# Extra expert passes of 32 tokens in four column groups, and the update of H behind the first silu product

## The chip, the core and the metric

The kernel runs on one core of a Trainium2 chip. The core has four compute engines with an instruction queue each, TensorE (PE), VectorE (DVE), ScalarE (ACT) and GpSimd (POOL), and SyncE (SP), which here issues the loads of weights. The metric is the device time of one execution in microseconds; shorter is better.

## The reference

Four residual layers over 256 tokens of width 1024. Each has a token mixer (gated DeltaNet in layers 0 and 3, differential attention in layer 1, a gated MLP in layer 2), a layer norm, a mixture of experts and a second layer norm. The change is in the mixture of experts, which is the same in all layers:

```
def grouped_moe(x, w_router, router_bias, w1, w3, w2):
    t = x.reshape(b * s, d)
    scores = jax.nn.sigmoid((t @ w_router).astype(jnp.float32))
    sel = scores + router_bias.astype(jnp.float32)
    grp_score = jnp.sum(lax.top_k(sel.reshape(-1, N_GROUPS, EXPERTS_PER_GROUP), TOP_K)[0], -1)
    best = jnp.argmax(grp_score, -1)
    in_group = (jnp.arange(N_EXPERTS) // EXPERTS_PER_GROUP)[None, :] == best[:, None]
    _, top_idx = lax.top_k(jnp.where(in_group, sel, -jnp.inf), TOP_K)
    ...
    for e in range(N_EXPERTS):
        h = jax.nn.silu(t @ w1[e]) * (t @ w3[e])
        out = out + gates[:, e:e + 1].astype(t.dtype) * (h @ w2[e])
    return out.reshape(b, s, d)
```

There are 16 experts with an inner width of 512. Each token goes to two of them, so 512 places are shared out, 32 to an expert on the average, but unevenly. All numbers are float32.

## The kernel before

**Tokens of an expert.** The kernel computes an expert only for the tokens that the router gave it. It gathers them with a product: a matrix `sel` of zeros and ones picks up to `CAP` = 64 of the 256 rows. An expert with more tokens gets extra passes: pass `n` takes the tokens at places 64n to 64n + 63. There can be up to three of them (`PASSES` = 4, with the first 64 as pass 0).

**A pair of experts.** `pair(it, lead, ...)` computes two experts, and exists once for each engine. For expert `j` of the pair, TensorE makes the up-projection `up` (L1989): for each of 8 blocks of the width, one product with w1 into partitions 0 to 63 of bank 2 + j and one with w3 into partitions 64 to 127. They are two column groups of the array, with 64 columns each. ScalarE makes the silu (L952), VectorE the product of silu and w3 half (L1507). Then `turn` (L1999) transposes the result, ScalarE copies it (L967), `down` (L2007) multiplies with w2, ScalarE copies the output (L977), and `scatter` (L2033) of the next pair gives it back to the token rows. VectorE adds that to H (L1473).

**Extra passes.** Behind the up-projection of each expert stands, on TensorE, ScalarE and VectorE alike, a test `counted[j] > CAP` (L2092 on TensorE), in it a loop over `n` (L2093), and in it a test whether pass `n` is needed (L2094). The count comes from the data, so all of this is in the program and is jumped over where it isn't needed. VectorE makes the selection `m_selg` and copies the columns of x into `m_x` (L1489, L1494) ahead of its product for the expert. TensorE makes `up` into bank 5, ScalarE the silu (L958), VectorE the product (L1522). TensorE transposes the selection (L1996) and h (L1999), ScalarE copies both (L960), TensorE makes `down` into bank 7, ScalarE copies (L962), TensorE scatters into banks 4 to 7 (L2116), and VectorE adds them to H (L1526). A semaphore, `baton`, is handed on at each step, so no step overlaps the next.

**The stage.** Of a layer's eight pairs, the first is the lead pair. While it runs, VectorE works out where the tokens of the other experts go, TensorE gathers all of them at once (`compact`, L2043), and VectorE writes H for the second residual: `H = XH * gB + bB` (L1461, L1465), the normalized rows times the gain plus the shift, four operations on 128 x 1024 numbers. On VectorE this stands behind the tables and ahead of the lead pair's first silu product. TensorE needs that product at block 7 of the second up-projection, which waits for bank 2. Pairs 1 to 3 and 4 to 6 are two turns of one loop, `pe.Fori(0, 2)` (L2138 is its branch), whose body holds three pairs; the eighth pair stands behind it.

**Weights.** An expert has w1, w3 and w2 of 2 MB each. SyncE issues the loads in order: w1 and w3 into a ring of six slots (L472), w2 into `w_slot` for even experts and into a part of `work` for odd ones (L475). Each waits for `weights_read`, which TensorE raises when it has read a slot: at the head of the second up-projection, of the first `turn`, of the second `down`, and of the next pair. An extra pass needs its expert's weights too, so it stands ahead of the release.

## Time and profile before

| | us |
|---|---|
| median of 3 runs | 1929.92 |
| lowest and highest | 1926.3, 1935.45 |
| the profiled execution | 1932.07 |
| its span | 1930.3 |
| TensorE busy (91% of the span) | 1756.9 |
| VectorE busy (35%) | 683.1 |
| ScalarE busy (24%) | 456.9 |

The span is what the profiler saw from the first to the last instruction; the execution's own time is 1.8 us more. A MATMUL row of the profile is one record; a float32 product is two of them, with two LDWEIGHTS (PEld).
### The profile page before, as it was taken

How to read it: one execution, taken by the hardware profiler on the slowest of the kernel's cores; microseconds unless marked ns; L12 is line 12 of the kernel's file. 1: busy time of each engine (PE TensorE's matmuls, PEld its weight loads, DVE VectorE, ACT ScalarE, POOL GpSimd, SP SyncE). 2: the span in 40 equal slices, each digit the busy share in tenths (PEclk: the TensorE clock that was granted, in tenths of full speed). 3: DMA queues.
4: the chain of work that ended last, by engine and by line, in shares of the span. 5: the costliest groups of instructions: out<-in, count | busy, mean ns of one | idle time of the engine just before them, and what ended most of it. 6: DMA issues, size and time to landing. Idle time of an engine off the chain costs nothing. (4 is left out here: it accounts for less than half of the span.)

```text
span 1930.3 us, 24276 instructions
## 1 busy us (share of the span) xinstructions
PE 1756.9 (91%) x8962; PEld 894.9 (46%) x8963; DVE 683.1 (35%) x1391; ACT 456.9 (24%) x894; POOL 149.1 (8%) x113
## 2 busy tenths in 40 slices
PE   8998979989897899899899988897989988899987
PEld 7867643333574443333244544332348757433332
DVE  3444462222425542222312226221243444532223
ACT  2664211111214111111111101111123834111111
POOL 1024100000300100000020100000030131100000
PEclk9999989999998899999999998898999999899999
DMA  9521168999932557679964236699993320579995
GB/s 336 188 95 46 50 273 359 428 428 423 338 131 87 196 231 311 243 304 429 406 248 168 109 158 283 261 410 395 427 357 131 131 88 2 196 299 427 428 428 204
DMA packets 84085, 504.47 MB, mean 261 GB/s; under 512 B 8259, under 2 KB 16500, under 8 KB 59132
## 3 DMA queue, kind: packets, MB, share of 16 engines
q1 hardware_dynamic: 72944, 488.65, 63.2%
q10 hardware_dynamic: 11020, 14.07, 2.2%
q8 instruction: 93, 1.52, 0.3%
q14 instruction: 28, 0.23, 0.0%
HBM read 501.64 MB, written 1.06 MB: 260 GB/s over the span
## 5 line engine op out<-in xcount | busy, mean ns | idle before, releaser
L1989 PE MATMUL bank<-ring,work 128*64 128x512 f32 x2176 | 476.9, 595 | 15.1 <-issue 10.4
L1989 PEld LDWEIGHTS bank<-ring,work 128*64 128x64 f32 x2176 | 156.4, 138 | 327.7 <-issue 319.0
L1507 DVE TENSOR_TENSOR work<-bank,work 64x512 f32<-64x512 f32 x64 | 67.9, 1062 | 539.2 <-ACT work L952 539.1
L1653 PE MATMUL bank<-HT,ring 128*128 128x256 f32 x1024 | 231.8, 387 | 0.0
L1653 PEld LDWEIGHTS bank<-HT,ring 128*128 128x128 f32 x1024 | 198.6, 194 | 37.2 <-issue 10.2
L1661 PE MATMUL bank<-ring,HT 128*128 128x512 f32 x448 | 197.4, 600 | 0.0
L2007 PE MATMUL bank<-w_slot,work 128*64 128x512 f32 x544 | 132.5, 632 | 18.6 <-DMA w_slot<-in_e_w 17.0
L952 ACT ACTIVATE work<-bank 64x512 f32<-64x512 f32 x64 | 37.7, 589 | 425.7 <-PE bank L1989 425.7
L1661 PEld LDWEIGHTS bank<-ring,HT 128*128 128x128 f32 x448 | 85.2, 193 | 103.6 <-issue 103.6
L2033 PE MATMUL bank<-work 128*128 128x512 f32 x256 | 121.4, 618 | 11.1 <-ACT work L977 6.0
L2007 PE MATMUL bank<-work 128*64 128x512 f32 x544 | 125.6, 604 | 5.6 <-DMA work<-in_e_w 4.0
L977 ACT ACTIVATE work<-bank 64x512 f32<-64x512 f32 x128 | 75.8, 592 | 202.9 <-PE bank L2007 202.2
L574 POOL TENSOR_SCALAR gB<-gB 128x1024 f32<-128x1024 f32 x7 | 20.8, 2967 | 1223.0 <-DMA bB<-in_ln_ffn_b 897.7
L1144 DVE SCALAR_TENSOR_TENSOR work<-bank,convcols,work 128x255 f32<-128x255 f32 x144 | 69.1, 481 | 103.6 <-ACT work L763 100.2
L1473 DVE TENSOR_TENSOR H<-bank,H 128x512 f32<-128x512 f32 x128 | 83.4, 685 | 40.6 <-PE bank L2033 39.0
L1686 PE MATMUL bank<-ring,work 128*128 128x512 f32 x192 | 85.8, 606 | 0.0
L2007 PEld LDWEIGHTS bank<-work 128*64 128x64 f32 x544 | 39.3, 139 | 85.7 <-issue 75.6
L2007 PEld LDWEIGHTS bank<-w_slot,work 128*64 128x64 f32 x544 | 38.3, 144 | 85.6 <-issue 83.9
L2033 PEld LDWEIGHTS bank<-work 128*128 128x128 f32 x256 | 47.1, 194 | 64.4 <-issue 62.7
L1686 PEld LDWEIGHTS bank<-ring,work 128*128 128x128 f32 x192 | 36.8, 194 | 45.0 <-issue 45.0
L1950 PE MATMUL bank<-ring,work 128*128 128x512 f32 x128 | 55.2, 593 | 1.3 <-DVE work L1338 1.3
L2043 PE MATMUL bank<-HT,work 128*128 128x512 f32 x128 | 56.0, 595 | 0.0
(294 smaller groups left out, 1583.4 us busy)
## 6 DMA issues: line engine op xcount, KB each, us to landing
ring<-in_e_w SPq DMA_DIRECT2D x128, 2048.0 KB, 14.3
w_slot<-in_e_w SPq DMA_DIRECT2D x32, 2048.0 KB, 14.5
work<-in_e_w SPq DMA_DIRECT2D x32, 2048.0 KB, 16.5
ring<-in_a_w_in SPq DMA_DIRECT2D x15, 2048.0 KB, 20.1
ring<-in_c_w_in SPq DMA_DIRECT2D x8, 2048.0 KB, 23.8
ring<-in_b_w_in SPq DMA_DIRECT2D x6, 2048.0 KB, 24.6
ring<-in_a_w_out SPq DMA_DIRECT2D x4, 2048.0 KB, 8.5
ring<-in_c_w_out SPq DMA_DIRECT2D x4, 2048.0 KB, 7.7
```

The lines of the kernel that those rows point to most:

```text
L977: ins = a(y_[CAP * j:CAP * (j + 1), nh * 512:(nh + 1) * 512], bank[b][nh * CAP:(nh + 1) * CAP, :], ACT.Copy)
L1144: ins = v.scalar_tensor_tensor(dst[:, back:SEQ], ps[:, 0:SEQ - back], convcols[:, j, col:col + 1], dst[:, back:SEQ], ALU.mult, ALU.add)
L1473: v.tensor_tensor(part(b), bank[b][:, :], part(b), ALU.add).then_inc(drained[b], 1)
L1507: v.tensor_tensor(by_m(h_[j]), bank[b][CAP:, :], sil[j][CAP:, :], ALU.mult).then_inc(drained[b], 1)
L1653: ins = mm(dst[:, 0:SEQ], wt[:, k, n * P:(n + 1) * P], HT[:, k, :], start=k == 0, stop=k == KC - 1)
L1661: ins = mm(dst[:, :], HT[:, k, tt * P:(tt + 1) * P], wt[:, k, :], start=k == 0, stop=k == KC - 1)
L1686: ins = mm(ps[:, :], turned(h, tt), wts[nh][:, h, :], start=h == 0, stop=h == HEADS - 1)
L1950: ins = mm(pss[tt][:, :], uT[:, k, tt * P:(tt + 1) * P], wts[k // 8][:, k % 8, :], start=k == 0, stop=k == 15)
L1989: ins = mm(bank[b][lo:lo + CAP, :], x[:, k, :], wt[:, k, :], start=k == 0, stop=k == KC - 1, skip_group_check=True)
L2007: ins = mm(bank[b][nh * CAP:(nh + 1) * CAP, :], h[:, m, :], w2[:, m, nh * 512:(nh + 1) * 512], start=m == 0, stop=m == 3, skip_group_check ...
L2033: mm(bank[b][:, :], selgT[:, tt * P:(tt + 1) * P], y_[:, nh * 512:(nh + 1) * 512], start=True, stop=True).then_inc(filled[b], 1)
L2043: ins = mm(ps[:, :], XH[:, tt, k * P:(k + 1) * P], sel_all[:, tt, :], start=tt == 0, stop=tt == TT - 1)
```

## The change

Two edits, in `experts` of all three engines.

First, extra passes take 32 tokens (`Q`): pass `n` takes places 32(n + 1) to 32(n + 1) + 31. `PASSES` becomes 1 + (256 - 64) / 32 = 7. `narrow_up` splits the 512 columns of w1 and of w3 in halves of 256 and writes four column groups of 32: 32 products with 256 columns each in place of 16 with 512. `narrow_turn` brings the two halves of h under one another by products with parts of the identity: 8 of them in place of 4 transposes. `narrow_down` writes four column groups too, two for each half of the output, of which one sums even and one odd blocks of the inner width. The selection `m_selg` holds its 32 columns four times over, so that the scatter sums these halves. The shifted places move from `placed` into `work`, and there are six instead of three of them (L1419).

Second, the four operations on H become `update_h()`, which VectorE runs behind the lead pair's first silu product; the selection of that expert's extra passes goes behind it as well.

```diff
+PASSES = 1 + (SEQ - CAP) // Q
...
+        m_sel, m_x = view(6144, TT, Q), view(6208, KC, Q)
+        m_place = view(6464, TT, PASSES * (E + 2))
...
-                                with act.If(counted[j] > n * CAP):
+                                with act.If(counted[j] > n * Q + Q):
...
-                                    a(m_sil[CAP:, :], bank[5][0:CAP, :], ACT.Silu).then_inc(baton, 1)
+                                    a(m_sil[CAP:, 0:SEQ], bank[5][0:CAP, 0:SEQ], ACT.Silu).then_inc(baton, 1)
...
-                                    a(m_turned, bank[6][:, :], ACT.Copy).then_inc(baton, 1)
+                                    a(m_turned[:, 0:SEQ + P], bank[6][:, 0:SEQ + P], ACT.Copy).then_inc(baton, 1)
...
                     for j in range(2):
                         b = 2 + j
-                        with dve.If(counted[j] > CAP):
-                            over_sel(it, j, 1)
+                        if not (lead and j == 0):
+                            with dve.If(counted[j] > CAP):
+                                over_sel(it, j, 1)
                         dve.wait_ge(silu_h, it * 2 + (E * i + j + 1))
                         v.tensor_tensor(by_m(h_[j]), bank[b][CAP:, :], sil[j][CAP:, :], ALU.mult).then_inc(drained[b], 1)
+                        if lead and j == 0:
+                            update_h()
+                            with dve.If(counted[j] > CAP):
+                                over_sel(it, j, 1)
...
+                def narrow_up(b, x, w1, w3):
+
+                    for k in range(KC):
+                        for g in range(4):
+                            ins = mm(bank[b][Q * g:Q * (g + 1), 0:SEQ], x[:, k, :], (w1, w3)[g // 2][:, k, g % 2 * SEQ:(g % 2 + 1) * SEQ],
+                                     start=k == 0, stop=k == KC - 1, skip_group_check=True)
+                    return ins
+
+                def narrow_turn(b):
+
+                    for tt in range(TT):
+                        tr(bank[b][:, tt * P:(tt + 1) * P], m_selg[:, tt, :], ident)
+                    for m in range(4):
+                        for half in range(2):
+                            ins = mm(bank[b][CAP * half:CAP * (half + 1), SEQ + Q * m:SEQ + Q * (m + 1)], m_h[CAP:, CAP * m:CAP * (m + 1)],
+                                     ident[CAP:, CAP + Q * half:CAP + Q * (half + 1)], start=True, stop=True, skip_group_check=True)
+                    return ins
+
+                def narrow_down(b, w2):
+
+                    h = m_turned[:, SEQ:SEQ + P].rearrange("p (m c) -> p m c", m=4)
+                    for m in range(4):
+                        for nh in range(2):
+                            g = 2 * nh + m % 2
+                            ins = mm(bank[b][Q * g:Q * (g + 1), :], h[:, m, :], w2[:, m, nh * 512:(nh + 1) * 512],
+                                     start=m < 2, stop=m >= 2, skip_group_check=True)
+                    return ins
...
-                                    up(5, m_x, w1, w3)[1].then_inc(baton, 1)
+                                    narrow_up(5, m_x, w1, w3).then_inc(baton, 1)
                                     pe.wait_ge(baton, b0 + (more + 4))
-                                    turn(6, [m_selg[:, tt, :] for tt in range(TT)], m_h)[1].then_inc(baton, 1)
+                                    narrow_turn(6).then_inc(baton, 1)
                                     pe.wait_ge(baton, b0 + (more + 6))
                                     w2 = down_weights(j)
-                                    down(7, m_turned[:, SEQ:].rearrange("p (m c) -> p m c", m=4), w2)[1].then_inc(baton, 1)
+                                    narrow_down(7, w2).then_inc(baton, 1)
```

TensorE, one extra pass in the loop over three pairs, before (the branch L2094 is at the row ahead; names are those of the buffers, with `work` for `m_x` and `m_turned`, `gB` for `m_selg` and `m_y`, `HT` for `m_h`):

```order
L2096 ISA
L2061 REGISTER_ALU
L2099 REGISTER_ALU
L1989 MATMUL bank<-ring,work 64x512 x16
L2107 REGISTER_ALU
L1996 MATMUL bank<-consts_sb,gB 128x128 x2
L1999 MATMUL bank<-consts_sb,HT 128x64 x4
L2109 REGISTER_ALU
L2073 ISA
L2007 MATMUL bank<-w_slot,work 64x512 x8
L2112 REGISTER_ALU
L2116 MATMUL bank<-gB,work 128x512 x4
```

And now, with the lines of the changed kernel (L2012 is `narrow_up`, L2019 and L2022 `narrow_turn`, L2032 `narrow_down`):

```order
L2129 ISA
L2094 REGISTER_ALU
L2132 REGISTER_ALU
L2012 MATMUL bank<-ring,work 32x256 x32
L2140 REGISTER_ALU
L2019 MATMUL bank<-consts_sb,gB 128x128 x2
L2022 MATMUL bank<-consts_sb,HT 64x32 x8
L2142 REGISTER_ALU
L2106 ISA
L2032 MATMUL bank<-w_slot,work 32x512 x8
L2145 REGISTER_ALU
L2149 MATMUL bank<-gB,work 128x512 x4
```

The steps keep their places; the products in them are twice as many at half the size in two of three.

VectorE, the lead pair, before:

```order
L1452 SCALAR_TENSOR_TENSOR HT<-HT,work 128x512
L1461 TENSOR_TENSOR H<-work,gB 128x8x128 x2
L1465 TENSOR_TENSOR H<-H,bB 128x1024 x2
L1481 TENSOR_LOAD counts
L1481 ISA x2
L1481 TENSOR_LOAD counts
L1481 ISA x2
L1504 COMPARE_AND_BRANCH
L1489 TENSOR_SCALAR gB<-consts_sb,placed 128x128
```

And now:

```order
L1483 ISA x2
L1510 TENSOR_TENSOR work<-bank,work 64x128x4
L1463 TENSOR_TENSOR H<-work,gB 128x8x128 x2
L1467 TENSOR_TENSOR H<-H,bB 128x1024 x2
L1513 COMPARE_AND_BRANCH
L1491 TENSOR_SCALAR gB<-consts_sb,work,placed 128x128
```

The four operations on H have moved from ahead of the lead pair's first silu product (L1507, now L1510) to behind it, and the test for its extra passes with them.

## Rows read from the trace of the kernel before

**Rows 1.** The page, part 1: busy time (share of the span) and instructions.
```profile
PE 1756.9 (91%) x8962; PEld 894.9 (46%) x8963; DVE 683.1 (35%) x1391; ACT 456.9 (24%) x894; POOL 149.1 (8%) x113
```

**Rows 2.** Windows, layer 1's experts: length, busy by engine, PEclk, DMA share, GB/s.
```profile
671.00:958.00 287.00, 267.01 (x1152) 99.49 (x1152) 90.13 (x174) 45.65 (x80) 0.00 (x0) 0.97 0.78 320
```

**Rows 3.** Timeline, first extra pass: start, length, engine, line, count, idle before.
```profile
740.85 0.33 SPq L475 DMA_DIRECT2D w_slot<-in_e_w  x1
...
743.23 13.90 PE L1989 MATMUL bank<-ring,work 128*64 128x512 f32 x64
...
757.18 0.59 ACT L958 ACTIVATE work<-bank 64x512 f32<-64x512 f32 x1 [6.28 <-PE bank L1989]
757.80 1.03 DVE L1522 TENSOR_TENSOR HT<-bank,work 64x512 f32<-64x512 f32 x1 [5.34 <-ACT work L958]
...
760.49 3.65 PE L2007 MATMUL bank<-w_slot,work 128*64 128x512 f32 x16 [0.78 <-ACT work L960]
...
764.84 1.99 PE L2116 MATMUL bank<-gB,work 64*128 64x512 f32 x8 [0.69 <-ACT gB L962]
...
767.10 13.95 PE L1989 MATMUL bank<-ring,work 128*64 128x512 f32 x64 [0.28 <-issue]
```

**Rows 4.** Timeline, then windows: the router's product of layer 0.
```profile
249.00 1.73 PE L1959 MATMUL bank<-HT,wr 128*32 128x256 f32 x16
...
249.00:250.40 1.40, 1.40 (x17) 0.77 (x16) 0.73 (x2) 1.38 (x3) 0.00 (x0) 0.51 0.99 421
```

**Rows 5.** Timeline, layer 0's mixer: short products with 64 columns.
```profile
167.76 1.15 PE L1751 MATMUL bank<-consts_sb,HT 64*64 64x64 f32 x32 [1.48 <-DVE HT L1233]
```

**Rows 6.** Windows, behind the third pass of layer 1.
```profile
817.60:832.80 15.20, 11.71 (x48) 3.81 (x46) 2.48 (x4) 1.78 (x3) 0.00 (x0) 0.89 0.00 0
```

**Rows 7.** Source lines L2093 (764 to 768 us) and L2118, TensorE's sequencer: min/median/max ns.
```profile
L2093 PEldq COMPARE_BRANCH  x3: 86/224/248, 765.0 to 766.7; - x3
...
L2118 PEldq ALU_OP  x4: 32/32/32, 764.9 to 1238.3; - x4
```

**Rows 8.** Timelines of TensorE: products within and behind the later passes.
```profile
793.69 5.08 PE L2033 MATMUL bank<-work 128*128 128x512 f32 x8 [2.54 <-DVE H L1526]
...
823.28 5.35 PE L2007 MATMUL bank<-w_slot,work 128*64 128x512 f32 x16 [0.78 <-ACT work L960]
...
1231.17 6.45 PE L2007 MATMUL bank<-work 128*64 128x512 f32 x16 [0.77 <-ACT work L960]
```

**Rows 9.** Timeline, layer 1's lead pair.
```profile
687.93 3.98 DVE L1461 TENSOR_TENSOR H<-work,gB 128x1024 f32<-128x1024 f32 x2
...
688.30 0.59 ACT L952 ACTIVATE work<-bank 64x512 f32<-64x512 f32 x1 [10.90 <-PE bank L1989]
...
691.95 2.36 DVE L1465 TENSOR_TENSOR H<-H,bB 128x1024 f32<-128x1024 f32 x2
...
694.34 1.03 DVE L1507 TENSOR_TENSOR work<-bank,work 64x512 f32<-64x512 f32 x1
...
695.43 1.08 PE L1989 MATMUL bank<-ring,work 128*64 128x512 f32 x4 [1.17 <-DVE work L1507]
```

**Rows 10.** Page; loop branch; layer 2's loop; DMA of 1302:1395, and of 378:466 us.
```profile
q8 instruction: 93, 1.52, 0.3%
...
L2138 PEldq COMPARE_BRANCH  x8: 76/142/6144, 374.3 to 1883.6; - x8
...
1316.26 16.87 PE L1989 MATMUL bank<-ring,work 128*64 128x512 f32 x64 [9.88 <-issue]
...
q8 instruction: 10, 0.16, 0.7%
...
q1 hardware_dynamic: 2588, 37.68, 100.6%
```

**Rows 11.** Waits of TensorE, 370 to 493 us, then 850 to 960 us.
```profile
PE bank L2007 <- DMA w_slot<-in_e_w: 7.9, 3, 2.8
...
PE bank L2007 <- DMA w_slot<-in_e_w: 1.2, 1, 1.2
```

More of the change, by code:

```diff
@@ L1991, in up, with turn @@
                     return head, ins
[L1993 to L1996 removed]
+                def turn(b, h):
                     for m in range(4):
```

52 lines of the change are left out of this document (24 added, 28 removed).

## The prediction

> **What bounds the kernel now.** I read the page first: TensorE is busy for 91% of the span [rows 1], so what shortens TensorE's path is worth its full length, unless the weights then become the limit. The second view is the stretch of an expert stage: in layer 1 it is 287 us long, 267 of them TensorE, with the DMA engines at 0.78 [rows 2]. So DMA has to be weighed in every term. The third is the timeline of one extra pass [rows 3]: here TensorE runs alone, and each of its short steps waits for ScalarE and VectorE and is waited for. There are four such passes. Evaluating the reference's router gives 73, 67 and 75 tokens for three experts of layer 1 and 65 for one of layer 2, all others at most 64, and L2118, the last instruction of a pass, ran four times [rows 7]. All four counts are at most 96, so each stays one pass with 32 rows too.
>
> **The work of a pass.** One MATMUL of the up-projection streams 512 columns; two column groups run beside each other, and 64 records take 13.90 us [rows 3], that is 32 rounds of 0.43 us, of which 16 are the pass's: 6.9 us. The new one has 64 records of 256 columns in four groups. The same form stands in the router's product L1959: 16 records in 1.73 us at a granted clock of 0.51, the 1.2 GHz level [rows 4]. With a tail of about 0.4 this is four rounds of 0.43 us at half the clock, so four groups do run at once; two at a time would have taken over 3.4 us. At 2.4 GHz a round is 0.21 us, and 16 rounds are 3.4 us: -3.5 us. The down-projection goes from 8 to 4 rounds of 0.43 us: -1.7. The silu (0.59) and the product (1.03) get half their columns: together between 0 and -0.8, I take -0.6, since most of such a time follows the columns; the copy of the turned columns has 384 instead of 512: -0.1. The turning of h becomes 8 products with the identity, 16 records in place of 4; 32 short records took 1.15 us [rows 5], so +0.3 (0 to 0.6). A pass does 5.6 us less, four 22.3 us. DMA doesn't take any of it: behind each of the three passes of layer 1 it stands still, as for all of 817.6 to 832.8, since slots are released behind the pass [rows 6], and only then runs on; loads and products move forward together. The one weight that comes near is w_slot for the first pass: issued at 740.85 into a full queue, read at 760.49, and then wanted some 5 us earlier [rows 3]. Were it late, that pass would lose up to 1 us.
>
> **More turns of the loop.** PASSES grows from 4 to 7, and a counted expert walks through all of them. TensorE's sequencer has two empty turns behind a pass; three tests of the loop and two skips lie within 765.0 to 766.7, 0.81 us a turn [rows 7]. They are hidden now: the next product starts 0.27 us behind L2116. Three more turns are 2.4 us, with no cover left. For two passes the next work is the second expert's up-projection: +2.4 each. For the other two TensorE waits 2.54 us for VectorE's additions anyway [rows 8]: +0.5 each. Sum: +5.8 us. ScalarE's and VectorE's own empty turns end before they are next wanted.
>
> **H behind the product.** In the lead pair the silu ends at 688.9, but VectorE's queue has L1461 and L1465 first (3.98 and 2.36 us), the product comes at 694.34, and TensorE stops 1.17 us for it [rows 9]. Moved ahead, the product ends at 690.0 and nothing waits. Then H is late: 690.0 + 6.35 = 696.3, where the second product now starts at 697.2 and would like 696.0. This delays nothing on TensorE, which has 14 us of compacting ahead. The released loads also go out 1.17 us sooner. Three more of the small operations that shift the places, 0.1 us each, fit into VectorE's wait for the gathered rows. Four stages: -4.7 us.
>
> **What TensorE's code costs.** In a non-lead pass there are 52 products and 2 transposes instead of 28 and 6; a product is two LDWEIGHTS and two MATMUL (L1989 counts 2176 for 1088), so a pass has 212 instead of 124 of them. The loop over three pairs has 1586 instructions now and 2114 then, counted in the built program. Code comes by its own queue in 16 KB packets of 256 instructions. There were 93 packets, nine more than the program has blocks: during the loop's second turn in layer 0 none came, in layer 2 ten [rows 10]. By position, the loop body touches 7 blocks in layers 0, 1 and 3, but 8 in layer 2; with one block read ahead this is 8 that stay and 9 that don't. There the branch back took 6.14 us (the largest of L2138, median 0.14), a second block was missing right behind it, TensorE was idle 9.88 us, and the clock fell, so that 13.90 us of products took 16.87: 12.9 us in all [rows 10]. The new body touches 9 or more blocks in every layer, so every branch back will miss. Positions put only one missing block there: 6.1 us, of which the some 40 instructions that TensorE holds ahead (40 x 0.107 = 4.3 us, less what the head of the loop needs) cover a part. From 9.88 less 6.1 I get 3.9 us idle and 1.6 for the clock, 5.5. Layer 2: 5.5 - 12.9 = -7.4. In layer 0 TensorE waits 7.9 us for w_slot alone behind that point [rows 11], and as long in layer 3, which takes the 5.5 up: 0. In layer 1 it is 1.2 us for w_slot [rows 11] and as much for the other expert's weights: 5.5 - 2.4 = +3.1. Further, a skipped pass is now a jump of 227 instead of 139 instructions, in the lead pair 291 instead of 203, more than a block. By position this skips a block that was never asked for in the lead of layers 0 and 1, and lands near a block's end in layer 2's lead and twice in layer 1. At 6.1 us a block less the cover, these are 2.4, 2.3, 1.9, 1.6 and 1.7: +10 (0 to 16).
>
> [...]
>
> **Clock.** Three of the four passes have products at the lower level in them or behind them: 5.35 and 6.45 us instead of 3.65, and 5.08 instead of 3.7 [rows 8]; with one more in layer 2, 7.6 us in all. The new passes are idle as long but shorter; I take +1 (-4 to +8).
>
> **Sum.** -22.3 + 5.8 - 4.7 - 7.4 + 3.1 + 10 + 1 = -14.5 us. The profiled execution took 1932.07 us, 2.1 above the median 1929.92; it would take 1917.6, and the median, from which the same is taken, 1915.4.
>
> **Rivals.** (1) The code never waits more than now: layer 2 keeps its 12.9, and the rest is -22.3 + 5.8 - 4.7 = -21.2, 1908.7 us. For it: seven branches back cost nothing. Against: none of them had a body of over 8 blocks. (2) A block takes a little longer than 6.1 us. The cover is a threshold at 4 us: above it every tenth counts at each of some dozen long jumps, in layers 1 and 2 without cover by DMA; at 7.2 us I get +14 on top, 1929. In layer 2 the second block took about 6.6 from when it could be asked for. (3) The column groups run in pairs: the 5.2 us of up and down aren't saved, and four passes give back 20.7: 1936.1, slower than before. It decides if x, one tile for four groups, has to be loaded for one after the other; L1959, whose groups each have a tile of their own, speaks against it. (4) The clock is at 1.2 GHz through each pass: its 8.7 us of products double, less the 1.9 each that it costs now: +27, 1943. It needs a fall already at the start of the pass, and in none of the four is it there now.
>
> **Chances.** Forecast 0.54 (1910 to 1922), (1) 0.19, (2) 0.14, (3) 0.06, (4) 0.07. A measurement of this kernel tells 0.5%, 9.6 us, from no change. Faster by more (below 1920.3): most of the forecast and all of (1), 0.63. Within: the rest of it and (2) and (3), 0.30. Slower: 0.07. The range of 8 in 10 goes from below (1) to (2): 1903 to 1931.
>
> **What would show it.** The narrow up-projection as 64 records in 3.6 us; a wait of some 2.7 us behind the passes with a second expert to come; the product of the lead pair at 689 instead of 694.3 and no wait of L1989 for it; the branch back at about 6 us in four layers, and some 20 more packets of code; waits for weights in layers 0 and 3 that shrink. Wrong it would be if the narrow records took 0.4 us a round, if no branch took over 1 us, or if layers 0 and 3, which DMA paces, got much shorter.

## The result

The kernel after took 1920.83 us, the median of 6 runs (1918.22 to 1922.42), beside 1930.63 us for the kernel before (6 runs, 1926.30 to 1937.05). The ratio is 0.9946, with a 95% interval of 0.9928 to 0.9964: faster, by about 10 us. That is 0.54%, just over what such a measurement tells from no change. The forecast was 1915.4, with a range of 1903 to 1931. The sign was right, the gain was two thirds of what was forecast, and the terms of the sum were off by more than the total shows: their errors partly cancelled.

The page's busy row of the kernel after, and the window of layer 1's experts that answers to [rows 2]:

```profile
PE 1748.8 (91%) x9138; PEld 900.6 (47%) x9139; DVE 682.8 (36%) x1403; ACT 455.6 (24%) x894; POOL 148.8 (8%) x113
...
671.00:958.00 287.00, 258.25 (x1284) 98.33 (x1284) 90.98 (x183) 44.69 (x80) 0.00 (x0) 0.95 0.80 329
```

TensorE is still busy for 91%, 8.1 us less than in [rows 1]. In layer 1's window it works 8.8 us less; the DMA engines stand at 0.80, not 0.78. The 0.95 ahead of it is PEclk, the mean granted clock as a share of the full one. No run shows a frequency: what the forecast calls 1.2 GHz is the granted clock of 0.51 in [rows 4], and its 2.4 GHz is 1.00, as in the kernel before over the up-projection at 743.30 to 757.10.

To see where the gain lies I measured each expert stage from the start of TensorE's first up-projection record to the start of its last scatter record, in every profile of this study. The last column is the time of the profiled execution less the median of its kernel. In us:

| kernel | layer 0 | layer 1 | layer 2 | layer 3 | profiled less median |
|---|---|---|---|---|---|
| before | 230.5 | 276.8 | 254.6 | 231.3 | +1.4 |
| after | 230.9 | 275.3 | 244.5 | 231.5 | +1.6 |
| h_alone | 229.1 | 276.7 | 252.1 | 229.6 | +1.5 |
| passes_alone | 231.9 | 281.4 | 249.9 | 234.1 | +3.6 |
| three_turns | 231.2 | 272.7 | 241.7 | 231.2 | +7.7 |
| counted_turns | 231.3 | 261.8 | 240.9 | 232.9 | +0.4 |
| counted_unrolled | 232.0 | 256.1 | 239.6 | 233.0 | -4.2 |
| short_at0 | 230.8 | 264.1 | 239.2 | 229.0 | -4.9 |
| short_counted | 230.4 | 259.2 | 239.3 | 228.8 | -0.2 |
| before_at0 | 230.3 | 277.2 | 246.7 | 229.9 | +6.2 |
| wide_long | 245.7 | 305.0 | 267.1 | 246.5 | +1.5 |
| wide_long88 | 233.1 | 286.0 | 254.9 | 237.6 | +3.3 |
| hint | 230.2 | 282.9 | 251.0 | 230.9 | +12.0 |
| counted_hint | 234.2 | 269.6 | 243.1 | 231.8 | +1.9 |

From before to after layer 2 gains 10.1 us and layer 1, which has three of the four passes, only 1.5. The stages of layers 0 and 3 do not move, and the parts between the stages take 1.3 us more. Sum: 9.7, the difference of the two spans (1930.3 and 1920.6).

One profile is one execution. Ahead of the first expert stage nothing differs between before and before_at0, yet TensorE was busy there for 238.8 us in the one profile and 244.6 in the other. So a difference of a stage by 1 or 2 us says little unless its rows say where it comes from, and the profiles of three_turns, before_at0 and above all hint are of executions well above their medians.

### The profile page after: what moved, and what is told of

Read it like the earlier page. It is cut to its first block and busy times, and to the rows that moved or that the text cites. A ratio compares the mean times of both kernels' runs of the same rounds, so it can differ in the third digit from the quotient of the medians.

```text
span 1920.6 us, 24784 instructions
## 1 busy us (share of the span) xinstructions
PE 1748.8 (91%) x9138; PEld 900.6 (47%) x9139; DVE 682.8 (36%) x1403; ACT 455.6 (24%) x894; POOL 148.8 (8%) x113
## 5 line engine op out<-in xcount | busy, mean ns | idle before, releaser
L1996 PE MATMUL bank<-ring,work 128*64 128x512 f32 x2048 | 459.0, 607 | 21.7 <-issue 21.7
L1996 PEld LDWEIGHTS bank<-ring,work 128*64 128x64 f32 x2048 | 150.2, 140 | 323.2 <-issue 322.0
L1510 DVE TENSOR_TENSOR work<-bank,work 64x512 f32<-64x512 f32 x64 | 68.2, 1065 | 545.5 <-ACT work L953 545.3
L1660 PE MATMUL bank<-HT,ring 128*128 128x256 f32 x1024 | 229.0, 383 | 0.0
L2066 PE MATMUL bank<-work 128*128 128x512 f32 x256 | 123.4, 627 | 6.7 <-ACT work L978 6.0
L2040 PE MATMUL bank<-w_slot,work 128*64 128x512 f32 x512 | 120.2, 612 | 9.3 <-DMA w_slot<-in_e_w 9.3
L2040 PE MATMUL bank<-work 128*64 128x512 f32 x512 | 115.5, 593 | 3.5 <-DMA work<-in_e_w 3.5
L2066 PEld LDWEIGHTS bank<-work 128*128 128x128 f32 x256 | 47.7, 196 | 61.5 <-issue 59.9
L2076 PE MATMUL bank<-HT,work 128*128 128x512 f32 x128 | 57.7, 610 | 0.0
## 6 DMA issues: line engine op xcount, KB each, us to landing
work<-in_e_w SPq DMA_DIRECT2D x32, 2048.0 KB, 16.3
ring<-in_a_w_in SPq DMA_DIRECT2D x15, 2048.0 KB, 20.1
ring<-in_c_w_in SPq DMA_DIRECT2D x8, 2048.0 KB, 21.9
```

Source lines behind the costliest of these rows:

```text
L1510: v.tensor_tensor(by_m(h_[j]), bank[b][CAP:, :], sil[j][CAP:, :], ALU.mult).then_inc(drained[b], 1)
L1660: ins = mm(dst[:, 0:SEQ], wt[:, k, n * P:(n + 1) * P], HT[:, k, :], start=k == 0, stop=k == KC - 1)
L1996: ins = mm(bank[b][lo:lo + CAP, :], x[:, k, :], wt[:, k, :], start=k == 0, stop=k == KC - 1, skip_group_check=True)
L2040: ins = mm(bank[b][nh * CAP:(nh + 1) * CAP, :], h[:, m, :], w2[:, m, nh * 512:(nh + 1) * 512], start=m == 0, stop=m == 3, skip_group_check ...
L2066: mm(bank[b][:, :], selgT[:, tt * P:(tt + 1) * P], y_[:, nh * 512:(nh + 1) * 512], start=True, stop=True).then_inc(filled[b], 1)
L2076: ins = mm(ps[:, :], XH[:, tt, k * P:(k + 1) * P], sel_all[:, tt, :], start=tt == 0, stop=tt == TT - 1)
```

## The profile after, by the forecast's steps

The first extra pass, TensorE's timeline (start, length, engine, line, count, idle before and what ended it). It answers to [rows 3].

```profile
748.00 7.04 PE L1996 MATMUL bank<-ring,work 128*64 128x512 f32 x32
754.97 3.66 PE L2012 MATMUL bank<-ring,work 128*32 128x256 f32 x64
759.76 0.44 PE L2019 MATMUL bank<-consts_sb,gB 128*128 128x128 f32 x2 [1.13 <-DVE HT L1529]
760.13 0.65 PE L2022 MATMUL bank<-consts_sb,HT 64*64 64x32 f32 x16
761.46 1.92 PE L2032 MATMUL bank<-w_slot,work 128*32 128x512 f32 x16 [0.68 <-ACT work L961]
764.10 1.99 PE L2149 MATMUL bank<-gB,work 64*128 64x512 f32 x8 [0.71 <-ACT gB L963]
768.71 8.78 PE L1996 MATMUL bank<-ring,work 128*64 128x512 f32 x32 [2.63 <-issue]
```

The narrow up-projection is 64 records in 3.66 us, the down-projection 16 in 1.92 instead of 3.65, the turning 0.65 instead of 0.46. So the four column groups run at once. The last row is the price of the turns: TensorE stands 2.63 us behind the pass where it stood 0.28, and the 32 records that follow take 8.78 us, where 32 of the same form take 7.04 in the first row.

The lead pair of layer 1, all engines, then TensorE alone; [rows 9] is the same place:

```profile
689.16 0.59 ACT L953 ACTIVATE work<-bank 64x512 f32<-64x512 f32 x1 [10.28 <-PE bank L1996]
...
689.78 1.07 DVE L1510 TENSOR_TENSOR work<-bank,work 64x512 f32<-64x512 f32 x1 [0.91 <-ACT work L953]
...
690.88 3.98 DVE L1463 TENSOR_TENSOR H<-work,gB 128x1024 f32<-128x1024 f32 x2
...
697.51 0.46 PE L2004 MATMUL bank<-consts_sb,work 64*128 64x64 f32 x4 [1.54 <-issue]
```

The product (L1510) comes at 689.78, directly behind the silu, and H behind it at 690.88. TensorE's stop of 1.17 us for the product is gone. In its place is a stop of 1.54 us "<-issue" before the turning of h, L2004: the sequencer was at a skip for 5.92 us (691.54 to 697.46) and handed no instruction on.

The next rows are, in this order, the page's count of code packets; all executions of the branch at the end of the loop over pairs (L2171) and of the tests of a pass (L2125), with min/median/max in ns; and what TensorE did behind three of them. They answer to [rows 10].

```profile
q8 instruction: 138, 2.26, 0.5%
...
L2171 PEldq COMPARE_BRANCH  x8: 76/3002/6396, 373.4 to 1874.0; - x8
...
L2125 PEldq COMPARE_BRANCH  x64: 75/424/6218, 268.8 to 1886.9; - x64
...
1303.45 16.67 PE L1996 MATMUL bank<-ring,work 128*64 128x512 f32 x64 [3.85 <-issue]
...
846.82 15.65 PE L1996 MATMUL bank<-ring,work 128*64 128x512 f32 x64 [3.64 <-issue]
864.00 0.46 PE L2004 MATMUL bank<-consts_sb,work 64*128 64x64 f32 x4 [1.53 <-issue]
...
864.50 5.39 PE L2066 MATMUL bank<-work 128*128 128x512 f32 x8
```

Four of the eight branches back now take 5.9 to 6.4 us (those taken, one in a layer; the other four fall through), and the longest test, which skips a pass, 6.2 us. Behind the branch back TensorE stood 3.85 us in layer 2, where it had been 9.88, and 3.64 in layer 1, where it had been nothing. The 64 records behind it take 16.67 and 15.65 us instead of 13.90. The third stop, 1.53 us at a skip, also has its slow work behind it: the scatter L2066 takes 5.39 us, where eight records take 3.70 elsewhere. The same at the first skip of layer 1's loop and in layer 2's lead pair, where compaction (L2076) takes 15.67 us instead of 14.00:

```profile
734.88 0.46 PE L2004 MATMUL bank<-consts_sb,work 64*128 64x64 f32 x4 [1.83 <-issue]
735.37 5.39 PE L2066 MATMUL bank<-work 128*128 128x512 f32 x8
...
1185.45 0.21 PE L2004 MATMUL bank<-consts_sb,work 64*128 64x64 f32 x1 [1.58 <-issue]
1185.68 15.67 PE L2076 MATMUL bank<-HT,work 128*128 128x512 f32 x32
```

TensorE's work goes on while its sequencer stands at such a branch. The windows start with the branch, and end where the array stops: first the branch back of layer 2 in the kernel before, then the lead pair's skip, the first skip of the loop and the branch back in layer 1 of the kernel after, and its branch back in layer 2. They answer to the forecast's "some 40 instructions" and its 4.3 us.

```profile
1302.03:1306.37 4.34, 4.34 (x22) 1.18 (x18) 0.00 (x0) 1.19 (x2) 0.00 (x0) 1.00 1.00 419
...
691.54:695.95 4.41, 4.41 (x22) 1.27 (x18) 4.38 (x3) 0.00 (x0) 0.00 (x0) 1.00 0.88 353
728.60:733.03 4.43, 4.43 (x22) 1.28 (x18) 0.00 (x0) 0.00 (x0) 0.00 (x0) 1.00 0.89 344
838.84:843.17 4.33, 4.33 (x22) 1.17 (x18) 0.00 (x0) 1.19 (x2) 0.00 (x0) 1.00 0.99 420
...
1295.26:1299.59 4.33, 4.33 (x22) 1.18 (x18) 0.00 (x0) 1.19 (x2) 0.00 (x0) 1.00 1.00 424
```

In each of the five, 22 MATMUL and 18 LDWEIGHTS records run in 4.33 to 4.43 us: the forecast's 40 instructions, and the cover that its figures for the jumps and the branch back rest on.

The blocks can be counted ahead of layer 0's experts. Both rows are of the kernel before, from 0 to 255 us, the window and TensorE's code packets:

```profile
0.00:255.00 255.00, 231.54 (x1878) 175.49 (x1879) 107.54 (x237) 111.09 (x214) 49.32 (x51) 0.96 0.45 155
...
q8 instruction: 15, 0.25, 0.4%
```

These are 3757 MATMUL and LDWEIGHTS records in 15 packets, 250 in one, with the sequencer's own instructions on top; and 1.52 MB in 93 packets [rows 10] are 16.3 KB each. That fits the forecast's 256 instructions in 16 KB. At blocks of 256 the loop of 1586 instructions is 6.2 blocks and touches 7 or 8, the one of 2114 is 8.3 and touches 9 or more. The forecast had each branch back miss there, and all four did (5.92 to 6.40 us).

## Experiments: the two edits apart

The edit of **h_alone** is the second half of the diff shown above, on the kernel before; **passes_alone** is the first half.

> The kernel before with the second edit alone: VectorE updates H behind the first product of the lead pair. My forecast gave this edit four times the 1.17 us for which TensorE waits for that product, 4.7 us, so it expects 1925.9 beside 1930.6. The rival, which the trace of the kernel after suggests: in layers 0 and 3 TensorE waits for weights later in the same stage, and takes the 1.17 us up there. Then only layers 1 and 2 gain, 2.3 us, and the kernel takes 1928.3.

Measured: 1927.29 us, ratio 0.9984 (0.9966 to 1.0003). Its interval holds both theories' times, 1925.9 and 1928.3, and no change at all. The waits decide it. These are TensorE's for weights in layer 0's experts:

```profile
PE bank L2013 <- DMA w_slot<-in_e_w: 7.9, 3, 2.8
...
PE bank L2013 <- DMA work<-in_e_w: 1.2, 1, 1.2
```

The kernel before has 7.9 and 1.2 us in the same place, and 1.1 for the product, which is gone here. In layer 3 the waits for weights are 9.2 us in place of 9.6. So no later wait takes the 1.17 us up, and the rival is out: the stop is saved in all four layers. Layers 0, 2 and 3 are 1.4 to 2.5 us shorter. In layer 1 the stop is gone too, but TensorE is busy for 1.1 us more, since the down-projections of the first two passes took 6.58 and 5.11 us, where both took 3.65 before, though the passes are the same; the granted clock was 0.55 and 0.71 over them. Which pass meets the lower clock changes from one profile to the next.

> The kernel after with H updated ahead of the product again, so the passes of 32 tokens alone. By my sum this is 4.7 us slower than the kernel after (1925.5); by the rival of the run before it 2.3 us (1923.1). If the two edits meet somewhere (the product's 5 us earlier also lets something else go earlier), the two single gains will not add up to the 9.8 us of both.

Measured: 1934.12 us, ratio 1.0012 (0.9992 to 1.0033). Both theories fail: the passes alone show no gain. The third sentence of the expectation is what happened: the edits are not additive, -3.1 and +2.3 us by the ratios, and together -10.4. What the one does for the other stands in two places of TensorE's timeline, the lead pairs of layers 1 and 2:

```profile
696.30 1.08 PE L1990 MATMUL bank<-ring,work 128*64 128x512 f32 x4 [1.16 <-DVE work L1508]
702.62 0.69 PE L1998 MATMUL bank<-consts_sb,work 64*128 64x64 f32 x4 [5.24 <-issue]
...
1190.05 1.08 PE L1990 MATMUL bank<-ring,work 128*64 128x512 f32 x4 [1.16 <-DVE work L1508]
1191.06 0.40 PE L1998 MATMUL bank<-consts_sb,work 64*128 64x64 f32 x3
1196.73 0.26 PE L1998 MATMUL bank<-consts_sb,work 64*128 64x64 f32 x1 [5.28 <-issue]
```

The stop for the product (1.16, L1990) is there as before. Behind it stands a second stop for code of 5.24 and 5.28 us, where the kernel after has 1.54 and 1.58. In layer 1 it is the skip over the second expert's pass. The sequencer spends about the same time on it in both kernels, 5.92 us in after and 6.25 here, but it comes to it at 691.54 there and at 696.31 here, just as the product lets the last four records go (696.30). The wait for the product sits in the second expert's up-projection, ahead of its last records, and the sequencer does not get past it. So the skip starts only when the product is there, with 1.08 us of work left on the array to cover it, where after had 4.4. In layer 2 no branch of the lead pair is long. The stop stands between the third and the fourth record of L1998, as it does in after (L2004 x1), so I take it for a block of code whose first instruction is there; it comes as much too late. Moving H is worth 1.17 us where no code is missing, and 1.17 + 3.7 where a skip misses. Two such places are 9.7 us of the 12.7 (0.66% of 1930, and known to some 5 us) between passes_alone and after.

## Experiments: what the length of the code costs

**wide_long** and **wide_long88** are the kernel before, with this behind each pass on TensorE (43 products in the first, 42 in its lead pair, and 22 in the second):

```
    pe.reg_add(steps_done, steps_done, PASS_STEPS + more)
+   with pe.If(counted[j] > SEQ - 1):
+       for _ in range(22):
+           mm(bank[7][0:Q, 0:Q], ident[:, 0:Q], ident[:, 0:Q], start=True, stop=True)
```

> The kernel before, wide passes and all, with each of the 40 bodies of a pass made as long as in the kernel after (88 instructions of TensorE more), by products in a branch that is not taken. Nothing that runs is changed but the distances that jumps cover. My theory of code that comes in blocks of 256 instructions: the branch back in layer 2 costs 6.6 us instead of 12.9, in layer 1 3 us more than the weights' waits cover, five long jumps 1.5 to 3.3 us each as in the kernel after, in sum 4.9 us slower than before (1935.5), with branches back of about 6 us in all four layers. The rival: the longer code costs nothing, and the waits in the kernel after come from what its passes do: 1930.6, with the branches back as they were.

Measured: 2003.47 us, ratio 1.0378 (1.0341 to 1.0415). A product is four instructions, so 43 of them made each pass 172 longer, not the 88 that the expectation says. A skip was then 311 instructions and more, over more than a block wherever it started. The tests of a pass and the code packets of this kernel:

```profile
L2092 PEldq COMPARE_BRANCH  x64: 77/2990/7125, 268.1 to 1969.6; - x64
...
q8 instruction: 161, 2.64, 0.5%
```

Half of the 64 tests now take some 3 us or more, 25 of them 5.9 to 7.1, and 73 us were lost on code of which nothing but four tests was executed. It is the strongest sign that the waits are for code. Of the 60 skips in after, 52 of them over 227 instructions and 8 over 291, 46 took under 0.5 us; of the 60 here, all over more than 256, it is 12. That fits the blocks of 256 of the forecast; no run varies the length more finely. The run with half the dose follows.

> The kernel before with each of the 40 bodies of a pass longer by 22 products of TensorE in a branch that is not taken, 88 instructions, so that jumps cover the distances of the kernel after (in wide_long there were 43 products, 172 instructions, so every skip went over more than a block). Nothing else is changed. My theory, code in blocks of 256 instructions of which a far jump skips one, with the waits of TensorE that passes_alone shows at its branches: lead pairs of layers 1 and 2, 5.2 and 5.3 us; pairs 1 and 4 of layer 1, 2.7 and 1.5; branch back in layer 1, 3.6 more than the weights' waits cover; in layer 2, 6.2 in place of 12.9: 11.6 us slower than before, 1941.9, with 138 packets of code. The rival: the passes of 32 themselves bring these waits about (their steps or their clock), and the longer code is free: 1930.3.

Measured: 1948.57 us, ratio 1.0080 (1.0051 to 1.0109), that is 15.5 us slower (9.9 to 21.1); the 11.6 expected lie in it. The rows are the branch back and the lead pair of layer 2:

```profile
L2141 PEldq COMPARE_BRANCH  x8: 76/3130/6522, 374.8 to 1898.9; - x8
...
1195.16 1.08 PE L1989 MATMUL bank<-ring,work 128*64 128x512 f32 x4 [1.17 <-DVE work L1507]
1201.12 0.69 PE L1999 MATMUL bank<-consts_sb,work 64*128 64x64 f32 x4 [4.88 <-issue]
```

The packets are 138 as in the kernel after, the branches back take 6.5 us and less, and layer 2's lead stands 4.88 us at its skip, behind the wait for the product as in passes_alone. In layer 1's lead there was no stop this time, against the expectation, and layer 3, for which it had nothing, is 6.3 us longer. That the total agrees is partly luck; I take it that which skips miss depends on where each starts in its block. So in the kernel before, code as long as that of after costs some 15 us, with the passes and their work unchanged but for the four tests. The rival, that the passes' own steps bring the waits about, is out.

**before_at0** is the kernel before with one argument more:

```
- with pe.Fori(0, 2) as it:
+ with nc.Fori(0, 2, engines=[pe.engine], head_slot={pe.engine: 0}) as it:
```

> The kernel before with TensorE's loop over three pairs placed so that its first instruction is the first of a block of 256, in all four layers; unused slots lie ahead of it. Nothing else is changed. The body of 1586 instructions then touches 7 blocks in every layer, where in layer 2 it touched 8. My theory: the branch back in layer 2 is free as in the others, the stop of 9.88 us and the slower 13.90 us of products behind it go, 12.9 us in all: 1917.3. The new position can cost up to 3 us at the entry of the loop. The rival: the number of blocks is not what counts, the long stop in layer 2 has another cause (a fetch that meets weights' transfers, for one): it stays, 1930.2.

Measured: 1925.72 us, ratio 0.9976 (0.9958 to 0.9994), a gain of 4.6 us. The branches of the loop's line (its entry and its end), and TensorE's waits for weights in layer 2's experts:

```profile
L2138 PEldq COMPARE_BRANCH  x12: 76/225/397, 303.7 to 1883.7; - x12
...
PE bank L2007 <- DMA w_slot<-in_e_w: 5.0, 2, 2.6
...
PE bank L2007 <- DMA work<-in_e_w: 1.2, 1, 1.2
```

The mechanism holds: no branch takes more than 0.4 us, where one took 6.14 [rows 10]. The price does not. Layer 2's stage is 7.9 us shorter, not 12.9, since TensorE now waits 6.2 us for w_slot and work, for which it did not wait before. The stop had given the weights time to come in. The profile as a whole is as long as that of before (1930.1 us), since it lost 5.5 us ahead of layer 0's experts, where the kernels are alike.

**short_at0** keeps TensorE's body of a pass only where it is used, and places the loop as before_at0 does; it leaves out the passes of all other experts:

```
+ if (d, j) in ((1, 1), (2, 0), (2, 1), (3, 0)):
      with pe.If(counted[j] > CAP):
...
+ with nc.Fori(0, 2, engines=[pe.engine], head_slot={pe.engine: 0}) as it:
```

> The kernel after with TensorE's code of a pass kept only in the four places of a layer's program where this input takes one (first pair of the loop, second expert; second pair, both; third pair, first), and the loop's first instruction at the start of a block. It leaves out the passes of all other experts, which have at most 64 tokens here, so what runs is the same as in the kernel after. The loop body is 1658 instructions, under 7 blocks of 256. My theory: no branch and no skip waits for code any more. In layer 1 the stops of 1.54, 1.84, 1.53 and 3.64 us go, with them the slower 1.7, 1.7 and 1.75 us behind three of them, less 2.4 us that the weights then ask for: 11.3. In layer 2 1.58 and 3.85 us and the slower 1.67 and 2.8, 9.9 us, of which the weights take some 5 back, as in before_at0. Layers 0 and 3 gain nothing. In all 16 us less than the kernel after: 1904.5. The rival, by which the waits come from the passes' own steps and not from the length of the code: 1920.8.

Measured: 1906.80 us, ratio 0.9884 (0.9861 to 0.9907), against 0.9946 for after. The branches of the loop's line (four at its entry, eight at its end), the tests of a pass, TensorE behind the loop's entry in layer 2, and its waits from layer 0's experts to the end:

```profile
L2172 PEldq COMPARE_BRANCH  x12: 76/228/3521, 296.8 to 1853.6; - x12
...
L2126 PEldq COMPARE_BRANCH  x32: 68/213/2658, 310.4 to 1830.5; - x32
...
1193.46 13.95 PE L1996 MATMUL bank<-ring,work 128*64 128x512 f32 x64 [1.27 <-issue]
...
PE bank L2040 <- DMA w_slot<-in_e_w: 21.9, 9, 2.8
...
PE bank L1996 <- issue: 6.6, 3, 2.8
```

Layer 1's stage is 11.2 us shorter than in after (expected 11.3), layer 2's 5.3 (expected 4.9). One stop of TensorE in the four stages still goes with a long branch: the one of 3.5 us, at the loop's entry in layer 2, ends at 1191.4, the instructions of the loop's head follow it, and the array stands 1.27 us. The rest of "issue" in that line are the empty turns behind two passes. The waits for w_slot have risen to 21.9 us, from 9.3 in after. So the length of the code cost the new kernel 12 us by the ratios (0.62%, known to some 6 us), more than the whole gain that was left of it. The two stages show 16.5, but this profile is of an execution 4.9 us below its median, and that of after of one 1.6 above.

The loop body here has 1658 instructions and spans 7 blocks of 256. The branch back, which goes to the first of the seven, took 0.21 to 0.23 us in all four layers, as in before_at0 (0.22): the first block was still in place.

## Experiments: the empty turns

**three_turns** is after with `Fori(1, 4)` in place of `Fori(1, PASSES)` on the three engines. **counted_turns** ends the loop at the passes needed, on all three engines:

```
- with pe.Fori(1, PASSES) as n:
-     with pe.If(counted[j] > n * Q + Q):
+ with pe.Fori(1, pe.snap(((counted[j] + (Q - 1)) >> 5) - 1)) as n:
```

> The kernel after with the loop over extra passes bounded at three turns on all three engines, as before, in place of six. It leaves out passes for experts of over 160 tokens, which this input does not have, so the same work runs and the code has the same length. My theory: three empty turns at 0.81 us are whole at the two passes with a second expert to come and 0.5 us at the two others, 5.8 us less than the kernel after: 1915.0. With the clock, which stands at its lower level in the first products behind such a pause (8.78 instead of 7.04 us), up to 3.5 us more: 1911.5. The rival: the pause behind a pass is the wait for code (a skip over the rest of the loop), not the turns; then nothing changes.

Measured: 1914.02 us, ratio 0.9903 (0.9870 to 0.9937). The median stands between two groups, three runs at 1909.8 to 1910.1 and three at 1917.9 to 1921.7, so the whole time settles little; the rows below do.

> The kernel after with the loop over extra passes ended at the number of passes that the expert needs, worked out of its count, on all three engines: no empty turn is left, and the test inside the turn goes. Everything is computed. three_turns, which still has two empty turns, was 6.8 us below the kernel after by the medians. My theory: two empty turns were hidden in the kernel before and are so here, so this is the same again, 1914.0, less up to 1 us for the tests. The rival: with the shorter passes they are no longer hidden, and the two turns give back up to 1.6 us at the two passes with a second expert to come and 0.5 us at the others, 4.2 us more: 1909.8. A changed position of the code can move either by some us.

Measured: 1910.56 us, ratio 0.9884 (0.9859 to 0.9909). The end of the first pass in three_turns, then the start and the end of the same pass in counted_turns:

```profile
769.94 1.99 PE L2149 MATMUL bank<-gB,work 64*128 64x512 f32 x8 [0.71 <-ACT gB L963]
772.16 7.09 PE L1996 MATMUL bank<-ring,work 128*64 128x512 f32 x32 [0.23 <-issue]
...
742.81 7.04 PE L1994 MATMUL bank<-ring,work 128*64 128x512 f32 x32
...
758.90 1.99 PE L2146 MATMUL bank<-gB,work 64*128 64x512 f32 x8 [0.71 <-ACT gB L962]
760.81 5.37 PE L1994 MATMUL bank<-ring,work 128*64 128x512 f32 x24
```

With two empty turns TensorE stands 0.23 us behind the pass, as in the kernel before; with five, 2.63. Three turns are 2.40 us, or 0.80 each, against 0.81 from [rows 7]. The slow products behind the pass are gone with the pause (7.09 us for 32 records). Without empty turns the whole pass is 18.00 us (742.81 to 760.81), against 23.87 before: 5.9 less, against the 5.6 of the forecast. The two turns that were hidden are still hidden but for 0.2 us. So the time of counted_turns is the rival's, but not for the rival's reason. By the ratios it is 3.7 us better than three_turns, which their intervals do not tell from nothing; in the profiles layer 1 is 10.9 us shorter. Most of that lies at the skips: at the first of layer 1's loop three_turns stands 2.92 us, and its next scatter takes 6.54 us in place of 3.70, where counted_turns has no stop at all. Its bodies are shorter, so every skip is at another place in its block.

**short_counted** joins short_at0 and counted_turns.

> short_at0 and the counted turns of counted_turns together; the same passes are left out as in short_at0. If what the length of the code costs and what the empty turns cost are separate, this takes what counted_turns and short_at0 save, less the waits for code that counted_turns had already lost by its other positions (some 4 us in layers 1 and 2): 1904.5 - 10.2 + 4, 1898. If the weights are the limit by then in layers 1 and 2 as they are in 0 and 3, less comes out: above 1902.

Measured: 1898.08 us, ratio 0.9843 (0.9818 to 0.9867), as expected from the single effects, within the some 5 us to which each is known. That fits two separate costs. It is the shortest time of this study, and it leaves out passes that another input may need.

## Experiments: code that comes in time

Measured: 1922.67 us, ratio 0.9940 (0.9917 to 0.9963), no better than after. **counted_hint** adds the same instruction ahead of each expert's up-projection, for the skip.

> counted_turns with the target of a branch announced ahead: at the top of the loop over pairs for the branch at its end, and ahead of each expert's up-projection for the skip over its passes. Everything is computed. My theory: the stops of 4.4 and 4.0 us at the branch back in layers 1 and 2 go, and the skips with it; the stop at the loop's exit that the run named hint showed instead (4.37 and 2.79 us) comes back in part. I expect 3 us less than counted_turns, 1907.5. The rival, by hint, where the time did not change: what the announcements save at one place they cost at another, 1910.6 or a little more for the 48 instructions added.

Measured: 1916.35 us, ratio 0.9937 (0.9913 to 0.9961), worse than counted_turns. From hint: the announcement, the branch back, and TensorE behind the loop's end in layer 1. From counted_hint, the branch back:

```profile
L2171 PEldq BRANCH_PREFETCH_HINT  x8: 45/48/55, 296.2 to 1796.1; - x8
...
L2171 PEldq COMPARE_BRANCH  x8: 89/226/3568, 372.0 to 1885.3; - x8
...
931.02 5.52 PE L1996 MATMUL bank<-ring,work 128*64 128x512 f32 x14 [4.37 <-issue]
...
L2180 PEldq COMPARE_BRANCH  x8: 81/3012/6468, 377.3 to 1869.6; - x8
```

An announcement works: in hint the longest branch back is 3.6 us, in layer 0, and in layers 1 and 2 it takes 0.36 us and does not stop TensorE. But the loop's last turn announces a branch that is not taken, and TensorE then stands 4.37 us in the eighth pair, at a place where after has no stop. No wait is seen there; that it is for the code behind the loop is my reading. The skips in layer 1 stopped TensorE longer than in after too (2.15, 3.26 and 2.29 us for 1.54, 1.83 and 1.53), and in layer 2 it waited 6.0 us for w_slot. This is the profile 12 us above its median, so how much of each is the announcement's doing stays open. With the skips announced too, the branch back is at 6.5 us again, as if the last announcement had taken the place of the first; that is an inference from these rows, no run separates it.

**counted_unrolled** needs no branch back: TensorE's loop over pairs is written out.

```
- with pe.Fori(0, 2) as it:
+ for it in range(2):
```

> counted_turns with TensorE's six pairs of an expert stage written out one behind the other instead of two turns of a loop over three. Everything is computed; the program grows by 8,193 instructions in the built program. My theory, by which a straight run of code is fetched ahead in time and only a branch back to blocks that are gone stops TensorE: the stops of 4.43 and 4.02 us in layers 1 and 2 go with the slower products behind them (1.7 and 2.6), and the weights ask for some 2.4 and 4 of it: 6 us less than counted_turns, 1904.5, with no stop of over 3 us in any of the four stages outside of weights. Each skip has a new position, which can cost up to 4 us at stops of 1.5 to 2 us. The rival: so much more code has to be read anyhow and competes with the weights, so nothing is gained: 1910.6 or more.

Measured: 1908.08 us, ratio 0.9883 (0.9850 to 0.9916). Layer 1 at the place where the loop turned in counted_turns, and the same place here; then the tests of a pass:

```profile
827.03 3.60 PE L2038 MATMUL bank<-work 128*64 128x512 f32 x16
835.06 16.20 PE L1994 MATMUL bank<-ring,work 128*64 128x512 f32 x64 [4.43 <-issue]
...
826.67 3.60 PE L2038 MATMUL bank<-work 128*64 128x512 f32 x16
830.11 13.90 PE L1994 MATMUL bank<-ring,work 128*64 128x512 f32 x64
...
L2123 PEldq COMPARE_BRANCH  x64: 70/392/6781, 269.3 to 1868.5; - x64
```

The stop of 4.43 us and the slow products behind it (16.20 instead of 13.90) are gone. Layer 1's stage is 5.7 us shorter than in counted_turns, layer 2's 1.3: there the waits for weights rose from 1.8 to 6.7 us and took the rest. The program is longer by some 8,200 instructions, yet 129 packets of code were read, fewer than the 138 of counted_turns, which would fit straight code that is read once. By the whole time the step is too small to be told (0.9883 and 0.9884). Both kernels compute everything and beat before and after: 1.2% below before.

## Why the prediction was near, and where it was not

- **The work of a pass** (-5.6 us) held: -5.6 in three_turns and -5.9 in counted_turns. Rival 3, groups in pairs, is out (3.66 us for 64 records).
- **The turns** (+5.8) were right for the two passes with a second expert to come (+2.35 and +2.20). The other two cost nothing at all: from the last records of the pass to the next scatter it is 4.94 us before and 4.95 after, as TensorE waited there for VectorE anyway.
- **The clock** (+1) is the term that was set too high. Added up over the four passes, from the main up-projection to the first work behind, the kernel after is shorter by 3.2, 5.2, 3.3 and 8.4 us, 20.1 with turns and clock in it, where the sum had 22.3 - 5.8 - 1 = 15.5. The turns are 1.2 us of the difference, the rest is work that ran at the lower level before and no longer does, more than fell to it anew. This difference is known to some 3 us only: over the same stretches the other profiles with passes of 64 lie between 3.0 us below and 1.4 above before, and those with passes of 32 and six turns between 1.6 below and 1.6 above after. In layer 2 the down-projection went from 6.45 us [rows 8], at a granted clock of 0.56, to 1.92.
- **H behind the product** (-4.7) held: the stop is gone in four layers, 1.15 to 1.17 us each, and by h_alone no wait for weights grew for it. What the forecast missed is that moving H also covers the skip in the lead pair, 3.7 us each in layers 1 and 2. It had that cover in its figures for the jumps (2.3 and 1.9) without saying whose it was, so the term looks like a sum of its own and is not one: without it the passes gain nothing.
- **The branch back** held in layer 1: 3.64 + 1.75 us against 5.5, and the weights' waits of 2.4 us went as said. In layer 2 the gain was 6.2 for 7.4 (3.85 + 2.77 stay). There the forecast gave nothing back to the weights, and TensorE now waits 2.2 us for them late in that stage. In layers 0 and 3, where the forecast had 0, TensorE stops 4.35 and 4.76 us, the waits for weights fall by 4.0 us each (9.1 to 5.1, 9.6 to 5.6), and TensorE is busy for 1.2 and 0.5 us more. That is +2.8 us in all, most of which the 2.3 us of the moved H hide, so that the stages stand still. Further, of the eight executions of the branch in [rows 10] only four go back, so three, not seven, came without a stop: less evidence for rival 1 than the forecast counted. Its "8 that stay", with one block read ahead, is an estimate that no run tells from 7: a branch back over 7 touched blocks took 0.21 to 0.23 us (before but for layer 2, before_at0, short_at0), over 8 it took 6.14 and 6.76 (layer 2 in before and h_alone), over 9 or more 5.9 to 6.5 (after, passes_alone, three_turns).
- **The long jumps** (+10) came to 11.5, by other parts. The stops were 1.54, 1.83, 1.53 and 1.58 us, less than forecast, and none in layer 0's lead, where a branch of 3.8 us stayed under cover. But three of them are followed by work at a lower clock, 1.69 us each at two scatters (5.39 for 3.70, granted clock 0.68) and 1.67 at the compaction (0.89). The forecast priced a jump by its stop alone. The "some 20 more packets" were 45.
- **Rivals 1 and 2**: 1 is out by wide_long88. A missed block took 5.9 to 6.5 us in most places, and up to 7.1 in passes_alone, 7.3 in three_turns and 7.6 in hint. Rival 2 is not what happened in the kernel after, but it was near: the same skip stands 1.83 us where its block takes 6.2 (after), 2.69 at 7.1 (passes_alone) and 3.26 at 7.6 (hint).

Layers 1 and 2 together: -20.1 for the passes, -2.3 for H, +3.0 and -6.2 for the branches back, +11.5 for the skips and +2.2 for the weights give -11.9; their stages show -11.6. With +0.6 in layers 0 and 3 and +1.3 between the stages it is the 9.7 us of the profiles. Against the forecast's -14.5 the passes brought 4.6 us more, while the branch back (3.4 in layer 2, 2.8 in layers 0 and 3), the skips (1.5) and the parts between the stages (1.3) took 9. That the total came so near is in part luck.

## What to carry to other kernels

Code that is not executed has a price: before a body of a conditional grows, compare the loop's length with what came back without a stop here (7 blocks of 256, not 8) and the skip's with one block, and see what covers a wait of 6 us at each skip: here 4.3 to 4.4 us of work under way. A wait of the array on another engine just ahead of a branch takes this cover away, so the stop of 1.17 us cost 4.9 in layers 1 and 2. Bound a loop over rare extra work by the count that it needs, not by the largest, and where a stage is near its weights' pace, count a saved stop only up to the next wait for weights.

## Of the hardware, not expected

- Of 60 skips of over 256 instructions (wide_long) 25 held TensorE's sequencer for 5.9 to 7.1 us and 12 for 0.5 or less; of the 60 in after, 52 of them of 227 instructions, 3 and 46. By the counts of the built programs, a loop of 1658 instructions over 7 blocks kept its first block (branch back 0.21 to 0.23 us, short_at0); one of 1586 over 8 did not (6.14, layer 2 in before), nor did one of 2114 over 9 or more (5.92 to 6.40, after).
- Behind three stops of 1.5 to 1.8 us in after (1.83 and 1.53 in layer 1's loop, 1.58 in layer 2's lead pair) TensorE's granted clock was 0.68, 0.68 and 0.89 over the next work, which took 1.7 us more. Window of the scatter behind the first skip of layer 1's loop in after (length, busy by engine, PEclk): 8 records in 5.39 us.

```profile
735.40:740.70 5.30, 5.30 (x9) 2.01 (x9) 2.08 (x3) 0.36 (x1) 0.00 (x0) 0.68 1.00 417
```

  The 1.54 us in layer 1's lead pair had no such effect (the compaction behind took 14.00 us, at a granted clock of 1.00), nor had the 2.16 us behind the second pass (the scatter took 3.69 us) or the stops of 1.13 and 0.71 us within the first.
- An announcement took 0.05 us, and the announced branch didn't stop TensorE in layers 1 and 2; behind the turn in which it was announced and not taken TensorE stood 4.4 us in layer 1.
